# Convolution end: modulation units regrouped, gates moved ahead, and the variance root as Ln and Exp on ScalarE

## What was changed

In the stream, the pair of modulation units ahead of `pw1` chunk 5 moves behind it, so that chunk 6 has two pairs ahead of it. The first tap of chunks 4 and 5 goes from ACT to DVE. PE takes six chunks' mean products and the gates of layer 0 ahead of the modulation units of index 20 and 21, and turns the last two units (22 and 23, or `(1, 10)` and `(1, 11)`) only after the variance products. The reciprocal on DVE and the square root on ACT become Ln of the PSUM sums (with EPS as bias) and Exp with scale -0.5, all on ACT.

```diff
@@ -47,10 +47,12 @@
 CONV_DVE = ((0,), (1,), (2, 3), (4, 5), (6, 7))
 CONV_ORDER = [c for cs in CONV_DVE for c in cs]
+FIRST_ACT = (2, 3, 6, 7)
 
 
 ADA_COLS = ((0, 2, 1, 3) + tuple(range(4, 12)), tuple(range(12)))
-FIRST = (["p"] + ["a"] * 4 + ["p"] * 2 + ["a", "a", "p"] * 5 + ["a"] * 10)
+PAIRS = {3: 1, 4: 1, 5: 0, 6: 2, 7: 1}
+FIRST = ["p"] + ["a"] * 4 + ["p"] * 2 + [x for c in PAIRS for x in ["a"] * (2 * PAIRS[c]) + ["p"]] + ["a"] * 10
 U_PW1 = [i for i, x in enumerate(FIRST) if x == "p"]
 _ada = [i for i, x in enumerate(FIRST) if x == "a"]
@@ -172,6 +174,7 @@
         mv = sb("mv", [P, NT, 2])
         rst = sb("rst", [P, NT])
+        eps = sb("eps", [P, 1])
         nmean = sb("nmean", [P, 2, NT])
         tmp_at = (nc.sbuf_base + 31) // 32 * 32
...
@@ -355,6 +358,9 @@
         def ada_bank(L, u):
             return bank[4 if L == 0 and u in (2, 3) else 4 + u % 2]
+
+        def gate_bank(b, b0, i):
+            return (6, 7, 1, 3)[i] if b == 0 else b0 + i
 
         def gate_part(stage):
@@ -641,11 +647,11 @@
 
                 L, g0 = b // 2, gate_part(b)
-                pe.wait_ge(s["mT_ready"], 96 if b == 0 else 48 * (L + 1))
+                pe.wait_ge(s["mT_ready"], 48 * (L + 1))
                 for c in range(2):
                     for h in range(2):
                         for i in range(4):
-                            ins = pe.matmul(bank[b0 + 2 * c + h][:, i * P:(i + 1) * P],
+                            ins = pe.matmul(bank[gate_bank(b, b0, 2 * c + h)][:, i * P:(i + 1) * P],
                                             mT[:, L, g0 + 4 * h + i, c:c + 1].broadcast_to([P, P]), ident,
                                             start=True, stop=True)
@@ -655,7 +661,7 @@
                     pe.matmul(bank[3][:, 0:P], sq[:, 0, 0:P], sq[:, 0, 0:P], start=True, stop=True)
 
-            pe.wait_ge(s["sq_zero"], 1)
+            pe.wait_ge(s["setup_ready"], 1)
             warm(20)
             pe.wait_ge(s["cond_ready"], 1)
@@ -687,8 +693,9 @@
             ada_done = 4
             for c in range(3, KC):
-                ada_pair(ada_done)
-                ada_done += 2
+                for _ in range(PAIRS[c]):
+                    ada_pair(ada_done)
+                    ada_done += 2
                 pw1(c)
             for u in range(ada_done, 20, 2):
@@ -703,19 +710,23 @@
 
             pe.wait_ge(s["glu_a"], 16)
-            for i in range(4):
+            for i in range(6):
                 mean_part(i)
+            gates(0)
             ada_pair(20)
-            ada_pair(22)
-            for i in range(4, KC):
+            ada_mm(1, 10)
+            ada_mm(1, 11)
+            for i in range(6, KC):
                 mean_part(i)
+            pe.wait_ge(s["gate_ready"], 4)
             for k in range(KC):
                 pe.wait_ge(s["sq_ready"], k + 1)
...
                 pe.matmul(bank[3][:, 0:P], mean_w, sq[:, k % 2, SAMPLE:TOK], start=(k == 0),
                           stop=(k == KC - 1)).then_inc(s["var_mm"], 1)
-            gates(0)
-            pe.wait_ge(s["gate_ready"], 4)
+            ada_tr(1, 10)
+            ada_tr(1, 11)
+            pe.wait_ge(s["mT_ready"], 96)
 
             def pw2_part(i, k, w_h, w_l):
@@ -1222,7 +1233,7 @@
                 for i in range(4):
                     act.wait_ge(s["gate_mm"], 4 * b + i + 1)
-                    A(gate_bc[:, i // 2, (i % 2) * 512:(i % 2 + 1) * 512], bank[b0 + i][:, :], ACT.Copy,
+                    A(gate_bc[:, i // 2, (i % 2) * 512:(i % 2 + 1) * 512], bank[gate_bank(b, b0, i)][:, :], ACT.Copy,
                       scale=1.0 if b == 0 else 1.0 / ALPHA).then_inc(s["gate_ready"], 1)
 
@@ -1270,20 +1281,22 @@
 
             for c in range(3, KC):
-                ada_pair(ada_done)
-                ada_done += 2
-                if c == 6:
-                    first_taps(4)
-                    first_taps(5)
+                for _ in range(PAIRS[c]):
+                    ada_pair(ada_done)
+                    ada_done += 2
                 pw1_evac(c)
                 if c == 3:
                     first_taps(2)
                     first_taps(3)
-            for u in range(ada_done, 24, 2):
+            for u in range(ada_done, 22, 2):
                 ada_pair(u)
                 if u == ada_done:
                     first_taps(6)
                     first_taps(7)
+                if u == 18:
+                    gate_evac(0)
+            ada_row(1, 10)
+            ada_row(1, 11)
 
             def pw2_high(n):
@@ -1300,9 +1313,14 @@
                     act.wait_ge(s["var_mm"], k - 1)
                 A(sq[:, k % 2, :], v[:, k, :], ACT.Square).then_inc(s["sq_ready"], 1)
-            gate_evac(0)
-            act.wait_ge(s["var_ready"], 2)
-            A(rstd, rstd, ACT.Sqrt).then_inc(s["rstd_ready"], 1)
+            ada_bias(1, 10)
+            ada_bias(1, 11)
+            act.wait_ge(s["var_mm"], KC)
+            act.wait_ge(s["setup_ready"], 1)
+            step(A(rstd[:, 0:SAMPLE], bank[1][:, :], ACT.Ln, bias=eps[:, 0:1]))
+            step(A(rstd[:, SAMPLE:TOK], bank[3][:, 0:P], ACT.Ln, bias=eps[:, 0:1]))
+            step.sync()
+            A(rstd, rstd, ACT.Exp, scale=-0.5).then_inc(s["rstd_ready"], 1)
             for k in range(KC):
                 act.wait_ge(s["normed"], k + 1)
@@ -1787,7 +1805,8 @@
                 V.reciprocal(rst[:, t:t + 1], rst[:, t:t + 1]).then_inc(s["ln_stat"], 1)
 
-            V.memset(sq[:, 0, 0:P], 0.0).then_inc(s["sq_zero"], 1)
+            link(V.memset(eps[:, :], EPS))
+            V.memset(sq[:, 0, 0:P], 0.0).then_inc(s["setup_ready"], 1)
             dve.wait_ge(s["par_loaded"], 16)
             for L in range(DEPTH):
@@ -1810,18 +1829,17 @@
 
             for chunks in CONV_DVE:
-                alone = len(chunks) == 1
                 for i, c in enumerate(chunks):
                     glu(c, V, step)
                     dve.wait_ge(s["glu_sig"], CONV_ORDER.index(c) + 1)
                     seams(i, c)
-                    if alone:
+                    if c not in FIRST_ACT:
                         out, shifted = taps(c)(HALO)
                         step(V.tensor_scalar(out, shifted, dw_w[:, c, HALO:HALO + 1], dw_b[:, c:c + 1], ALU.mult, ALU.add))
                 step.sync()
                 for i, c in enumerate(chunks):
-                    if not alone:
-                        dve.wait_ge(s["first_tap"], c - 1)
+                    if c in FIRST_ACT:
+                        dve.wait_ge(s["first_tap"], FIRST_ACT.index(c) + 1)
                     at = 9 * GRID_W - HALO
                     step(V.tensor_tensor(v[:, c, at:at + 2 * HALO], v[:, c, at:at + 2 * HALO],
@@ -1857,11 +1875,6 @@
                 V.tensor_tensor(v_l[:, k, :], v[:, k, :], v_h[:, k, :].bitcast(F32), ALU.subtract).then_inc(s["v_low"], 1)
 
-            dve.wait_ge(s["var_mm"], 8)
-            step(V.tensor_scalar(rstd[:, 0:SAMPLE], bank[1][:, :], EPS, None, ALU.add))
-            link(V.tensor_scalar(rstd[:, SAMPLE:TOK], bank[3][:, 0:P], EPS, None, ALU.add))
-            V.reciprocal(rstd[:, 0:SAMPLE], rstd[:, 0:SAMPLE]).then_inc(s["var_ready"], 1)
-            V.reciprocal(rstd[:, SAMPLE:TOK], rstd[:, SAMPLE:TOK]).then_inc(s["var_ready"], 1)
             pw2_low(1)
             dve.wait_ge(s["rstd_ready"], 1)
             dve.wait_ge(s["centered"], 8)

```

More of the change, by code:

```diff
@@ L337, in build @@
         o_added = [sem(f"o_added{i}") for i in range(2)]
-        names = """tap_ready first_tap z_late route_tr pool_zero rows_loaded sq_zero first_landed xin_act rows_tr wo_high wo_low yT_low half_copied pool_step par_loaded cst_loaded ln_loaded ssdp_loaded state_loaded
+        names = """tap_ready first_tap z_late route_tr pool_zero rows_loaded setup_ready first_landed xin_act rows_tr wo_high wo_low yT_low half_copied pool_step par_loaded cst_loaded ln_loaded ssdp_loaded state_loaded
             dve_step act_step fold_ready turn_mm turn_a turn_v adab_ready cond_ready ada_mm mrow_ready ada_tr mT_ready
             lgT_ready hT_tr hTs_ready hTp_ready gate_mm gate_ready pw1_done glu_a glu_sig conv_ready mean_mm centered
-            sq_ready var_mm var_ready rstd_ready normed v_ready v_high v_low pw_high pw_low f_mm f_added ln_stat ln_normed x_ready
+            sq_ready var_mm rstd_ready normed v_ready v_high v_low pw_high pw_low f_mm f_added ln_stat ln_normed x_ready
             logits_mm lg_ready exp_ready aff_ready top_ready slots_ready hback_tr hback_ready z_stored rows_stored
```

## The program it belongs to

```python
def ada_mod(cvec, w, b):                         # for both layers, 12 units of 512 columns each
    m = jax.nn.silu(cvec) @ w + b                # shift, scale, gate, twice
...
hp, hs = y * (1 + sc) + sh                       # context (128 tokens) and latent (512 tokens)
u = h @ pw1_w + pw1_b
a, g = jnp.split(u, 2, axis=-1)
u = a * jax.nn.sigmoid(g)
v = depthwise_conv2d(grid, dw_w, dw_b, 1, 31)    # 31 taps along rows of 64 (or 128) tokens
v = jax.nn.silu(layer_norm(v, ln_g, ln_b))       # (v - mu) * rsqrt(var + 1e-5) * g + b
m = v @ pw2_w + pw2_b
y = layer_norm(ALPHA * y + gate * m, ln_mix_g, ln_mix_b)
```

## Where the time went without the edit

| what | before |
| --- | --- |
| median of three runs | 2135.89 us |
| the profiled execution's own time | 2138.22 us |
| its span | 2136.4 us |
| PE, DVE, ACT busy, share of the span | 94%, 61%, 23% |
| 205 to 232 us: DVE busy, granted clock of PE, DMA share | 26.83 of 27 us, 0.87, 0.95 |
| 232 to 258 us: DVE busy, granted clock of PE, DMA share | 26.00 of 26 us, 0.75, 0.99 |
| last tap ends; mean subtracted from; variance sums end | 258.23; 263.71; 274.67 us |
| normalising multiply from; first `pw2` product at | 281.86; 285.75 us |
| one 512-column pair of mean products at the start of a stretch, later | 2.06, 1.02 us |

### Profiler output for the unedited kernel

The page is one execution under the profiler, slowest core; times in us unless marked ns, Lnnn a source line. Parts: engine busy times, 40 slices in busy tenths (PEclk is TensorE's granted clock), DMA queues, the critical chain, the costliest instruction groups (busy, mean ns, idle before and its releaser), DMA issues.

```text
span 2136.4 us, 37406 instructions
## 1 busy us (share of the span) xinstructions
PE 1997.5 (94%) x16084; PEld 1260.6 (59%) x16084; DVE 1305.1 (61%) x2412; ACT 484.0 (23%) x1099; POOL 213.6 (10%) x176
## 2 busy tenths in 40 slices
PE   8999888799999999888999998998969999999994
PEld 5555367245556445487697797886743555654443
DVE  1999986354455446276784684776945445545634
ACT  3122354100000000156354245235330000000002
POOL 1000003100000000100201101111050000000000
PEclk9999799999999999989999999999979999999997
DMA  8356905999999999921134123231299999999995
GB/s 352 138 197 246 383 28 235 358 407 395 392 405 396 393 394 403 347 91 61 35 108 95 60 72 76 99 78 32 83 394 405 394 392 407 394 396 396 404 400 174
DMA packets 85557, 561.56 MB, mean 263 GB/s; under 512 B 9360, under 2 KB 14496, under 8 KB 29456
## 3 DMA queue, kind: packets, MB, share of 16 engines
q1 hardware_dynamic: 71456, 508.88, 59.5%
q0 software_dynamic: 12496, 45.05, 8.4%
q10 hardware_dynamic: 1440, 5.24, 0.6%
HBM read 522.96 MB, written 36.18 MB: 262 GB/s over the span
## 4 chain that ended last, share of the span: by engine, by line
PE 76%; DMA 10%; DVE 6%; ACT 4%; issue 2%; POOL 1%; SPq 0%; ACTq 0%; DVEq 0%; POOLq 0%
PE bank L765 17%; PE bank L767 11%; PE bank L793 5%; PE bank L797 4%; DMA scr<-w_moe 4%; PE bank L921 3%; PE bank L567 3%; PE bank L922 3%; PE bank L924 3%; PE bank L800 3%; DMA ring<-w_stream 2%; DVE scr L1834 2%; ACT scr L1567 2%; PE bank L1144 2%; PE bank L1139 2%
## 5 line engine op out<-in xcount | busy, mean ns | idle before, releaser
L1905 DVE STREAM_TRANSPOSE scr<-scr 32x256 f32<-32x256 f32 x360 | 156.7, 435 | 353.2 <-DMA scr<-h_rows,slot_i 342.7
L765 PE MATMUL bank<-scr 128*16 128x512 f32 (+1 forms) x1872 | 271.6, 592 | 1.4 <-DMA scr<-w_moe 1.3
L767 PE MATMUL bank<-scr 128*32 128x512 f32 (+1 forms) x624 | 271.4, 592 | 0.0
L765 PE MATMUL bank<-ring,scr 128*32 128x512 f32 (+1 forms) x1656 | 245.2, 600 | 1.2 <-DVE scr L2012 1.2
L767 PE MATMUL bank<-ring,scr 128*32 128x512 f32 x552 | 244.9, 600 | 0.0
L1327 ACT ACTIVATE tmp<-bank 80x512 f32<-80x512 f32 x64 | 34.5, 588 | 922.6 <-PE bank L767 922.6
L1834 DVE SCALAR_TENSOR_TENSOR scr<-scr,par 128x490 f32<-128x490 f32 (+14 forms) x240 | 176.7, 795 | 2.1
L1905 DVE STREAM_TRANSPOSE scr<-tmp 32x256 f32<-32x256 f32 x384 | 167.1, 435 | 12.2
L793 PE MATMUL bank<-scr 128*32 128x512 f32 (+1 forms) x816 | 140.5, 592 | 5.5 <-issue 2.5
L1620 POOL DMA_INDIRECT z_rows<-hT,slot_i x32 | 47.6, 1489 | 931.4 <-DVE hT L1953 931.4
L797 PE MATMUL bank<-scr 128*32 128x256 f32 x544 | 139.7, 379 | 0.0
(11 more groups left out here) (342 smaller groups left out, 4301.3 us busy)
## 6 DMA issues: line engine op xcount, KB each, us to landing
scr<-w_moe SPq DMA_DIRECT2D x172, 1024.0 KB, 25.7
ring<-w_moe SPq DMA_DIRECT2D x132, 1024.0 KB, 25.0
ring<-w_stream SPq DMA_DIRECT2D x38, 2048.0 KB, 10.2
X<-w_moe SPq DMA_DIRECT2D x40, 1024.0 KB, 25.4
hT<-w_moe SPq DMA_DIRECT2D x20, 1024.0 KB, 25.5
ln_gb<-w_moe SPq DMA_DIRECT2D x20, 1024.0 KB
ring<-w_stream SPq DMA_DIRECT2D x11, 1024.0 KB, 5.1
X<-z_rows SPq DMA_DIRECT2D x15, 512.0 KB, 6.0
```

The costliest lines, as they stand in the source:

```text
L765: pe.matmul(bank[b0 + i][g:g + m, :], xin[E % 2][:, k, g:g + m], w[:, i * 512:(i + 1) * 512], start=(k == 0), stop=(k == KC - 1))
L767: ins = pe.matmul(bank[b0 + i][96:96 + n, :], xin[E % 2][:, k, o:o + n], w[:, 3 * 512:4 * 512], start=(k == 0), stop=(k == KC - 1))
L1905: V.transpose(dst[q:q + 32, :, o:o + 32], src[o:o + 32, :].rearrange("p (k c) -> p k c", c=P)[:, :, q:q + 32]).then_inc(done, 1)
```

## Timing with the edit

Slower: a run takes 0.52% more time than it did.

| | before | after |
| --- | --- | --- |
| median of 20 runs each | 2135.6 us (2131.35 to 2143.69) | 2146.35 us (2139.94 to 2152.95) |
| ratio to before, with its 95% interval | | 1.0052 (1.004 to 1.0063) |
| profiled execution: its time, its span | 2138.22, 2136.4 us | 2150.06, 2148.2 us |
| PE, DVE busy | 1997.5, 1305.1 us | 2000.8, 1300.0 us |
| last tap ends | 258.23 us | 269.29 us |

The kernel became 0.5% slower. PE and DVE are busy for about as long as before; what grew is waiting, and it grew ahead of the last tap.

The account below looks back on a forecast made before the run. DVE was taken to bound the part up to the last tap, the rest shifting with it. Last tap and subtraction 5 us late, no gain in the tail: 5 us more, 2141 us, with 8 chances in 10 for 2129 to 2149.

Parts of the forecast that it names:

- the case slower by over 0.5%: Whole kernel: it takes over 0.5% longer than before; chance 0.13, against 0.77 for within 0.5% and 0.10 for faster.
- The waits ahead of chunks 4 and 5 go: DVE, pair (4,5): waits of some 5.7 us go for two first taps of about 0.6 us; pair 4.5 us earlier.
- Two pairs last 17.6 us: PE behind a pw1 chunk: 11.2 us of work lasts 17.6 us, waiting for weights; chunks 6 and 7 some 6.4 us late.
- ACT makes the first taps of chunks 6 and 7 only after the next pair: ACT, chunks 6 and 7: first taps end near 221 instead of 214.65; last tap at about 263 us, 5 us late.
- Fewer mean parts at the end give 3 us: Behind the last units: two mean parts fewer, worth up to 3 us, but later weights; subtraction put at 5 us late.
- Ln and Exp, with two extra table loads, bring nothing: Tail: adds, reciprocals and root go; Ln, two extra table loads of about 1.3 us and the last biases come: no gain.
- The slower way: Variance, after PE's longer idle: eight steps at the low clock, about 1 us more each, 8 us, giving 2149 us.
- The rest only shifts: From the mean, variance and root chain to pw2 and on: the rest of the kernel should only shift with that.

## Afterwards

### Why the time came out at the edge of the forecast

The forecast was 2141 us, 5 us more than before, with 2129 to 2149 as the range. Measured were 2146.35 us, 10.75 more (ratio 1.0052, 1.004 to 1.0063). The direction was right, and so was the wait for weights that it was built on; but the forecast size was half of the measured one, since PE's lower clock behind the waits had no term in its sum. The time lies in the range because the range was wide: its upper end stood for a low clock elsewhere. By the median the outcome is the case slower by over 0.5%, which was given 0.13, though the interval reaches down to 1.004.

**The main cause.** Two pairs of modulation units now follow each other ahead of `pw1` chunk 6, with a ring of three slots. PE runs out of weights in the second pair, its clock falls to 1.2 GHz and stays there into chunk 6, chunks 6 and 7 come late, and DVE, which sets the end of the convolution, waits 10.8 us for chunk 7. The stream order with the first taps of chunks 4 and 5, put alone into the old kernel, makes it 2145.42 us against 2134.08 (ratio 1.0052), all of the loss. With only an eighth of the bytes loaded for the third and fourth unit behind chunk 5 and the same work, the changed kernel takes 2134.58 us (ratio 1.0005). With one pair ahead of each chunk again it takes 2137.1 us (1.0017). With idle products of PE in the two waits it takes 2141.95 us against 2136.16 (1.0028): about 6 us of the loss are the waits themselves, and about 5 the clock.

- *The waits ahead of chunks 4 and 5 go, and that pair comes 4.5 us earlier.* Right: its taps started 4.1 us earlier. It brought nothing, since chunk 7 was not there. With one pair ahead of each chunk again it did: the last tap ended 3.6 us earlier than before.
- *Two pairs last 17.6 us, as in the same pattern of the old trace, so chunks 6 and 7 come 6.4 us late.* This is the term that was mis-sized. In the profile the two pairs lasted 20.4 us and chunk 6 20.2 instead of 17.5, and chunk 7's sigmoid ended at 219.6 instead of 206.8 us, 12.8 late. The weights landed about as forecast (PE took up the last unit 13.4 us after chunk 5, 13.8 in the old pattern); what was missing is PE's clock. It fell to 1.2 GHz at about 163.8 us, behind the first wait and during the third unit, and was back only at 180.8; the last unit and its turn took 3.64 and 3.58 us instead of 1.92 and 1.95, and chunk 6 ran its first 5 us at that level. In the old trace that pattern happened to have the clock back for its last unit. With idle products in the waits the pairs took 17.4 us, chunk 6 17.5, and the kernel 2141.95 us, close to the forecast's 2141 and 5.8 us more than before. The forecast took one stretch, in one state of the clock, as the pattern's length.
- *ACT makes the first taps of chunks 6 and 7 only after the next pair, so they end near 221, and the last tap falls at about 263 us.* Right in kind (though 221 and 42.85 us of taps add up to 264): the waits of 3.69 and 0.56 us moved to this pair. With the chunks 12.8 us late the first taps ended at 226.3 and the last tap at 269.3. With the waits filled the last tap ended at 262.8 us, and at 261.1 in one run with the old root, where the clock was back for the last unit.
- *Fewer mean parts at the end give 3 us, the later weights of pw2 take them; the subtraction comes 5 us late.* Right in kind, small in size: it came 13.1 us late, 11.1 of them from the last tap, and the rest because DVE waited 5.33 us for the split weights of `pw2` though the mean was there. With the old stream order this cost is larger, as the convolution no longer hides it: the last tap 3.6 us early, and still the first `pw2` product 4.8 us late.
- *Ln and Exp, with two extra table loads, bring nothing.* Right, but only one load was extra, as the square root had one of its own (1.28 us at 278.89): 6.8 us from variance to multiply against 7.2, and with the root alone in the old kernel 2135.28 against 2136.16 us (ratio 1.0001).
- *The slower way: PE at the low clock for all eight variance steps, 8 us.* The clock was the reason, but elsewhere. Only the first two steps were slow (2.05 and 1.92 us instead of 1.02 to 1.13), and the whole took 2.25 us more, 13.2 against 11.0 from the subtraction to the last product.
- *The rest only shifts.* The first `pw2` product came 15.1 us late and the end 11.8. The old kernel's profile is the odd one: from that product to the end it has 1850.7 us, the changed one 1847.4, and the six others of this study 1843.9 to 1847.9. So about 3 us are a matter of which execution was profiled; the medians, 10.75 us apart, are the better measure.

Open stays what the new order of means, gates and last units costs by itself: it was not run alone. The changed kernel with the old stream order, 3 us above the kernel before, holds it together with the root and the moved first taps. The four runs with the old root in the changed kernel, median 2152.81 us, follow the clock: 2137.61 us at a mean granted clock of 0.964, and 2150.77 to 2158.87 at 0.955 to 0.953. Why it was low in three of them is open; the trace of the fastest and the root alone in the old kernel give the root no part in it.

### What to carry to other kernels

When steps of a weight stream are regrouped, count the slots: here a ring of three covered two units in a row, and the third and fourth waited 2.29 and 2.79 us, though DMA was only 16% busy in the 20 us behind them. Price a wait of PE by two terms, the wait itself and what the work behind it costs at the lower clock; read the second from several executions, as it varies. And when work is moved ahead of a step that frees a slot, ask which later load this delays: here, by the trace, six mean parts and the gates held back the weights of `pw2` (with the old stream order DVE waited 9.90 us for them); they were not run alone.

### What the runs showed of the hardware

- The same instructions up to the last tap, waiting for the same transfers, ended them at 269.3 us in one execution and at 261.1 in another. Of these 8.2 us, 5.6 lie between the ends of chunks 5 and 6 and 2.5 ahead of that, and in both a unit's products took the time of 2.4 GHz (1.92 us), that of 1.2 (3.64 us), or one between where the granted clock changed under way (2.77 and 3.40 us). The changed kernel's 20 times spread from 2139.94 to 2152.95 us, and went with the mean granted clock of the whole run (correlation -0.85): at 0.962 and 0.961 it took 2139.94 and 2140.1 us, at 0.955 from 2149.63 to 2151.64. With the waits filled, ten times lay within 2140.12 to 2146.01. The Trainium skill, "TensorE: Matmul & The Clock Gate", section "Part 1: The HAM clock gate", says of a kernel's start that the number of slow products differs between runs of the same kernel; these two traces show it in the middle of one.
- Ln and Exp behind each other took a table load each, 1.28 us at 292.51 and again at 294.77 us, and the one for SiLU followed at 296.82. The Trainium skill, "ScalarE: Activation LUTs", section "Table sets: the hidden batching unit", counts one load for Ln then Exp, as one set has both. Here the measurement says two; with one, the multiply could start 1.3 us earlier, an estimate from the trace's load.
